# Placing the last two expert pairs' results with TensorE instead of a round trip through DRAM, with gates applied per slot and outputs stored by tile

### Which function is being tuned?

```
g_prob = softmax(x @ wg + bg);  g_w, g_idx = top_k(g_prob, 1)
e_w, e_idx = top_k(softmax(logits of that group), 2);  e_w = e_w / sum(e_w)
y = sum over the token's two experts e of  g_w * e_w[e] * (silu(x @ w_gate[e]) * (x @ w_up[e])) @ w_down[e]
ctx = ctx + mc[5] * y          # gate row of the context tokens
lat = lat + ms[5] * y          # gate row of the latent tokens
```

### What does the change do?

1. The two engines' half copies into two `YS` buffers become two halves on VectorE into one buffer `YS`; pair 15 goes to a buffer of its own, `YLAST`. Each half is scaled with `SHARE` and, in the same instruction, multiplied with a gate row per slot, `GS`. `gates(i)` makes `GS` for pair i from the two groups' gate rows (the context row plus `LATENT` times the difference of the rows); `LATENT` says whether a slot's token is latent. ScalarE's `copy_y` is gone. VectorE's copy of pair i waits until scatter i-1 has landed.
2. Pairs 14 and 15 are not scattered. `hot` makes two one-hot matrices `HOT` (slots x 384 tokens) from `IDXF`, a float copy of the slots' tokens, and `place` lets TensorE multiply them with `YS` and `YLAST` into two banks per token tile: per tile four matmuls of 128x128x512. `add_placed` adds those banks to `X`.
3. `results_back` waits for fourteen scatters, and in layer 0 it stands ahead of the three weight blocks of layer 1. `combine` is two adds of rows of `YG` to `X`, with no gate; tile 0's stands ahead of pair 15's copy.
4. Every stream reads the overflow flag ahead of the pairs, and the waits for the end of the pairs and for the end of the fallback stand inside the branch.
5. GpSimd's loads after layer 0's pairs no longer stand behind two scatters; the gate rows of layer 1 wait for `placed`. `mod_free` is signalled after the third `add_placed`.
6. At the end each tile is scaled as soon as its norm is there, and SP stores it with a DMA of its own.

```diff
-        YS = [GATE[:, 0, q, :] for q in range(2)]
+        YS = GATE[:, 0, 0, :]
+        GS = GATE[:, 0, 1, :]
+        YLAST = cut(SET + 7168, (D,))
+        HOT = cut(SET + 8192, (LAST, TOK))
...
+        def token_banks(layer, t):
+            first = number[("hT", 1, t, 0)] if layer == 0 else 2 * t
+            return [(first + n) % BANKS for n in range(2)]
...
@@ SP
-                for q in range(2):
-                    sp.wait_ge(y_out[q], 16 * PAIRS // 2 * (layer + 1))
+                sp.wait_ge(y_out, 16 * PUTS * (layer + 1))
...
             pairs(0)
+            results_back(0)
             sp.wait_ge(y_filled, PAIRS - 1)
             for n in range(first1, first1 + RING):
                 load(n)
-            results_back(0)
...
+            for t in range(NT):
+                sp.wait_ge(out_ready, 6 + t)
+                out = O[0][0] if t == 0 else O[1][0, (t - 1) * P:t * P]
+                sp.dma_start(out, MIX[:, t, :]).then_inc(y_stored, 16)
@@ GpSimd
-                    scatter(i - 1)
-                scatter(PAIRS - 1)
+                    if i <= PUTS:
+                        scatter(i - 1)
...
-            for q in range(2):
-                pool.wait_ge(y_out[q], 16 * PAIRS // 2)
+            pool.wait_ge(placed, NT)
@@ TensorE
+            def place(layer):
+                B = PAIRS * layer
+                pe.wait_ge(hot_ready, layer + 1)
+                for t in range(NT):
+                    for k in range(LAST):
+                        for n, b in enumerate(token_banks(layer, t)):
+                            pe.wait_ge(y_copied, B + PAIRS if k or b in (5, 6) else B + PAIRS - 1)
+                            y = (YS, YLAST)[k][:, n * 512:(n + 1) * 512]
+                            last = nc.tensor.matmul(banks[b][:, :], HOT[:, k, t * P:(t + 1) * P], y,
+                                                    start=(k == 0), stop=(k == LAST - 1))
+                    last.then_inc(placed, 1)
@@ every stream
-                pe.wait_ge(pairs_over, layer + 1)
-                with pe.If(overflow(pe)):
+                with pe.If(over[0]):
+                    pe.wait_ge(pairs_over, layer + 1)
@@ VectorE
+                def gates(i):
+                    v.scalar_tensor_tensor(out=GS, in0=GATE[:, 1, 1, :], scalar=LATENT[:, i:i + 1], in1=GATE[:, 1, 0, :],
+                                           op0=ALU.mult, op1=ALU.add).then_inc(gates_ready, 1)
+                    dve.wait_ge(gates_ready, B + i + 1)
                 def copy_y(i):
                     dve.wait_ge(y_filled, B + i + 1)
-                    if i >= 2:
-                        dve.wait_ge(y_out[i % 2], 16 * (PAIRS // 2 * layer + i // 2))
-                    v.tensor_scalar(YS[i % 2][:, 0:512], banks[5][:, :], SHARE[:, i:i + 1], None, ALU.mult).then_inc(y_copied["v"], 1)
+                    y = YS if i + 1 < PAIRS else YLAST
+                    if i + 1 < PAIRS:
+                        at_least(dve, y_out, 16 * (PUTS * layer + i))
+                    for n in range(2):
+                        cs = slice(n * 512, (n + 1) * 512)
+                        ins = v.scalar_tensor_tensor(out=y[:, cs], in0=banks[5 + n][:, :], scalar=SHARE[:, i:i + 1], in1=GS[:, cs],
+                                                     op0=ALU.mult, op1=ALU.mult)
+                    ins.then_inc(y_copied, 1)
...
                 for i in range(PAIRS):
                     activate(i)
                     if i:
                         copy_y(i - 1)
                     if i + 1 < PAIRS:
                         copy_x(i + 1)
+                    if i == PAIRS - 2:
+                        hot()
+                    if i:
+                        dve.wait_ge(y_copied, B + i)
+                    gates(i)
+                combine(layer, 0)
                 copy_y(PAIRS - 1)
...
             def combine(layer, t):
                 dve.wait_ge(y_back[t], 16 * (layer + 1))
-                y1, y2 = YG[:, t, :], YG[:, NT + t, :]
-                link(v.tensor_tensor(y1, y1, y2, ALU.add))
-                link(v.tensor_tensor(y1, y1, GATE[:, 1, 0 if t == 0 else 1, :], ALU.mult))
-                link(v.tensor_tensor(X[:, t, :], X[:, t, :], y1, ALU.add))
+                for j in range(2):
+                    link(v.tensor_tensor(X[:, t, :], X[:, t, :], YG[:, j * NT + t, :], ALU.add))
+
+            def add_placed(layer, t):
+                dve.wait_ge(placed, NT * layer + t + 1)
+                for n, b in enumerate(token_banks(layer, t)):
+                    cs = slice(n * 512, (n + 1) * 512)
+                    ins = v.tensor_tensor(X[:, t, cs], X[:, t, cs], banks[b][:, :], ALU.add)
+                link(ins)
                 dve.sem_inc(to_act, 1)
...
                 if layer:
-                    combine(0, 0)
+                    add_placed(0, 0)
                     combine(0, 1)
                     normalised(0)
+                    add_placed(0, 1)
                     combine(0, 2)
-                    dve.sem_inc(mod_free, 1)
                     modulated("hT", 1, 0)
                     normalised(1)
+                    add_placed(0, 2)
+                    dve.sem_inc(mod_free, 1)
...
-            for t in range(NT):
-                combine(1, t)
+            add_placed(1, 0)
+            combine(1, 1)
             dve.wait_ge(final_in, 16)
+            final(0)
+            add_placed(1, 1)
+            combine(1, 2)
+            final(1)
+            add_placed(1, 2)
+            final(2)
```

More of the change, by code:

```diff
@@ L18 @@
 SETS = 3
+LAST = 2
+PUTS = PAIRS - LAST
 CAP = 64
@@ L398, in build @@
         stored = sem("stored")
+        y_stored = sem("y_stored")
         out_ready = sem("out_ready")
@@ L416, in build @@
         y_filled = sem("y_filled")
-        y_copied = {"v": sem("y_copied_v"), "a": sem("y_copied_a")}
-        y_out = [sem(f"y_out{i}") for i in range(2)]
+        y_copied = sem("y_copied")
+        y_out = sem("y_out")
+        hot_ready = sem("hot_ready")
+        gates_ready = sem("gates_ready")
+        placed = sem("placed")
         y_back = [sem(f"y_back{i}") for i in range(NT)]
@@ L514, in _ @@
         def _(sp):
+            over = [None]
             def load(n):
@@ L571, in load_expert @@
                     sp.dma_start(every_dn, wd(layer, e)).then_inc(F[f"dn_in{q}"], 16)
-                sp.wait_ge(pairs_over, layer + 1)
-                with sp.If(overflow(sp)):
+                with sp.If(over[0]):
+                    sp.wait_ge(pairs_over, layer + 1)
                     load_expert(0, 0, None)
@@ L1170, in _ @@
                 assign(layer)
+                over[0] = overflow(pe)
                 pairs(layer)
                 every_expert(layer)
+                place(layer)
         @block.scalar
@@ L1307, in pairs @@
                     copy_act(i)
-                copy_y(PAIRS - 1)
             def every_expert(layer):
                 F = fb[layer]
-                act.wait_ge(pairs_over, layer + 1)
-                with act.If(overflow(act)):
+                with act.If(over[0]):
+                    act.wait_ge(pairs_over, layer + 1)
                     with act.Fori(0, EXPERTS // 2) as i:
@@ L1442, in _ @@
                 done(nc.scalar.activation(RT[:, 256:280], RT[:, 256:280], ACT.Exp))
+                act.wait_ge(idx_ready, layer + 1)
+                over[0] = overflow(act)
                 pairs(layer)
@@ L1728, in copy_x, with hot @@
                     v.tensor_copy(XGT[:, 4:8, :], banks[1][:, :].rearrange("p (c n) -> p c n", c=4)).then_inc(xt_ready["v"], 1)
+                def hot():
+                    for k in range(LAST):
+                        for t in range(NT):
+                            ins = v.tensor_scalar(HOT[:, k, t * P:(t + 1) * P], ktab[:, 0:P], float(t * P),
+                                                  IDXF[:, PUTS + k:PUTS + k + 1], ALU.add, ALU.is_equal)
+                    ins.then_inc(hot_ready, 1)
                 copy_x(0)
+                dve.wait_ge(mod_gate_in, 32 * (2 * layer + 2))
+                link(v.tensor_tensor(GATE[:, 1, 1, :], GATE[:, 1, 1, :], GATE[:, 1, 0, :], ALU.subtract))
                 for i in range(PAIRS):
@@ L1760, in chain @@
                     dve.wait_ge(F["chain"], chained[0])
-                dve.wait_ge(mod_gate_in, 32 * (2 * layer + 2))
-                with dve.If(overflow(dve)):
+                with dve.If(over[0]):
+                    chain(v.tensor_tensor(GATE[:, 1, 1, :], GATE[:, 1, 1, :], GATE[:, 1, 0, :], ALU.add))
                     chain(v.memset(YACC, 0.0))
```

45 lines of the change are left out of this document (18 added, 27 removed).

### What does the profiler show before the change?

One profiled execution on the slowest core, in us unless ns is written; L12 is line 12 of the kernel. 1 busy time (PEld: TensorE's weight loads), 2 busy tenths in 40 slices (PEclk: granted clock), 3 DMA queues, 4 the chain that ended last, 5 costly groups with the idle time before them and its releaser, 6 DMA issues.

```text
span 1284.7 us, 14061 instructions
## 1 busy us (share of the span) xinstructions
PE 1004.2 (78%) x5638; PEld 565.0 (44%) x5638; DVE 438.6 (34%) x973; ACT 239.8 (19%) x512; POOL 108.8 (8%) x137
## 2 busy tenths in 40 slices
PE   4899799966679759988787079999995699788870
PEld 3455544756574433333333054566645333333320
DVE  1336202467882431111110244888424211111114
ACT  2043002222310301111111121233212011111111
POOL 0400000000000001111101200000000011111110
PEclk8899998887789859998989579999996699989995
DMA  9655774482539509999995821003366299999934
GB/s 361 202 203 190 282 294 149 165 278 85 196 133 392 231 25 367 424 424 426 425 425 241 304 65 52 0 1 131 138 256 245 85 391 425 423 426 426 424 153 158
DMA packets 84276, 321.90 MB, mean 251 GB/s; under 512 B 10448, under 2 KB 14032, under 8 KB 59376
## 3 DMA queue, kind: packets, MB, share of 16 engines
q1 hardware_dynamic: 67680, 287.29, 56.2%
q0 software_dynamic: 14752, 28.86, 6.5%
q10 hardware_dynamic: 1776, 4.81, 0.9%
HBM read 313.26 MB, written 28.62 MB: 266 GB/s over the span
## 4 chain that ended last, share of the span: by engine, by line
PE 54%; DMA 25%; DVE 14%; issue 3%; ACT 1%; SPq 1%; POOL 0%; DVEq 0%; ACTq 0%; POOLq 0%; PEldq 0%
PE bank L739 24%; DMA ARENA<-in_moe_w_up 16%; PE bank L975 10%; PE bank L995 4%; DMA ARENA<-h_dram,ARENA 4%; PE bank L826 3%; PE bank L847 2%; PE bank L765 2%; PE bank L1095 2%; DMA ARENA<-in_even_w_in 2%; PE bank L747 2%; PE bank L874 1%; DMA ARENA<-y_dram 1%; DMA ARENA<-in_mod_w 1%; PE bank L964 1%
## 5 line engine op out<-in xcount | busy, mean ns | idle before, releaser
L975 PE MATMUL bank<-ARENA 128*64 128x512 f32 x1024 | 251.3, 647 | 61.4 <-DMA ARENA<-in_moe_w_up 53.5
L739 PE MATMUL bank<-ARENA,hT 128*128 128x512 f32 (+3 forms) x480 | 188.2, 553 | 10.3 <-DMA ARENA<-in_even_w_in 7.1
L975 PEld LDWEIGHTS bank<-ARENA 128*64 128x64 f32 x1024 | 83.5, 149 | 207.5 <-issue 192.2
L739 PEld LDWEIGHTS bank<-ARENA,hT 128*128 128x128 f32 x480 | 92.7, 195 | 101.0 <-issue 81.1
L1718 DVE TENSOR_TENSOR ARENA<-bank,ARENA 128x256 f32<-128x256 f32 x32 | 13.6, 424 | 311.4 <-ACT ARENA L1280 311.4
L995 PE MATMUL bank<-ARENA 128*64 128x512 f32 x512 | 115.8, 592 | 1.2 <-ACT ARENA L1297 1.2
L995 PEld LDWEIGHTS bank<-ARENA 128*64 128x64 f32 x512 | 39.8, 137 | 70.4 <-issue 68.7
L739 PE MATMUL bank<-hT,ARENA 128*128 128x384 f32 x192 | 65.2, 502 | 6.1 <-DVE hT L1844 5.4
L765 PE MATMUL bank<-ARENA,cond 128*32 128x128 f32 x1536 | 53.2, 297 | 18.0 <-DMA ARENA<-in_mod_w 16.8
L1280 ACT ACTIVATE ARENA<-bank 128x256 f32<-128x256 f32 x32 | 12.3, 383 | 290.3 <-PE bank L975 290.3
L641 POOL DMA_INDIRECT y_dram<-GATE,ARENA x32 | 31.9, 997 | 385.6 <-PE bank L964 249.6
(11 more groups left out here) (283 smaller groups left out, 1076.1 us busy)
## 6 DMA issues: line engine op xcount, KB each, us to landing
ARENA<-in_moe_w_gate SPq DMA_DIRECT2D x32, 2048.0 KB, 24.8
ARENA<-in_moe_w_up SPq DMA_DIRECT2D x32, 2048.0 KB, 30.6
ARENA<-in_moe_w_down SPq DMA_DIRECT2D x32, 2048.0 KB, 24.7
ARENA<-in_mod_w SPq DMA_DIRECT2D x24, 2048.0 KB, 9.8
ARENA<-in_even_w_in SPq DMA_DIRECT2D x6, 2048.0 KB, 14.8
y_dram<-ARENA POOLq DMA_DIRECT2D x2, 3072.0 KB, 22.4
ARENA<-y_dram SPq DMA_DIRECT2D x6, 1024.0 KB, 10.1
GATE<-mod_dram POOLq DMA_DIRECT2D x8, 512.0 KB, 6.3
```

Source lines behind the costliest of these rows:

```text
L739: last = nc.tensor.matmul(out, lhs(c), rhs(c), start=(c == 0), stop=(c == chunks - 1))
L975: last = nc.tensor.matmul(banks[2 + i % 2][64 * e:64 * e + 64, :], XGT[:, c, 64 * e:64 * e + 64], w[:, e, :, c, :], start=(c == 0), stop=( ...
```

### How fast was the old version?

| what | value |
|---|---|
| median of three runs | 1275.12 us |
| profiled execution | 1286.78 us, its span 1284.7 us, mean granted TensorE clock 0.881 |
| busy in the span | TensorE 1004.2 us, VectorE 438.6, ScalarE 239.8, GpSimd 108.8 |
| DMA | 321.90 MB, mean 251 GB/s |
| chain that ended last, by engine | TensorE 54%, DMA 25%, VectorE 14%, issue 3% |

### What was expected?

The prediction took weight bytes to bound the pair stage, with serial hand-overs of 43.9 and 36.8 us behind it. Gains 20.4 + 11.1 - 0.5 = 31.0 took the median 1275.12 to 1244 us; range 1235 to 1261.

### Faster or slower?

Faster: a run takes 2.9% less time than it did.

The kernel before took 1278.28 us (median of 4 runs, 1273.49 to 1284.06) and the changed one 1240.29 us (4 runs, 1237.88 to 1250.21), a ratio of 0.971 with a 95% interval of 0.966 to 0.976. In a later comparison the changed kernel took 1245.60 us (6 runs) against 1278.17 (11 runs): 0.976, interval 0.972 to 0.981. Over all runs taken together the medians are 1242.8 (10 runs) and 1275.8 (44 runs), 33 us apart. The forecast was 1244 us.

What follows compares the result with a forecast made beforehand.

Steps and rivals of the forecast that it cites:

- sum of 31.0: Whole kernel: gains of 20.4 us in layer 0 and 11.1 at the end, less 0.5 for small added work.
- Hand-over of layer 0: From layer 0's last down product to layer 1's projections: projections start at 732.2 instead of 752.6, gain 20.4 us.
- The working up to copy 15: Layer 0, VectorE: copy 14, gates 15, two adds of tile 0, then copy 15 ending at 710.7, product done at 708.77.
- three matmuls follow copy 15: Layer 0, TensorE: tile 0's placement has three matmuls left after pair 15's copy, 2.6 us, ending at 713.3.
- the branch stalls: Rival: a code-fetch stall of 2.7 us on TensorE and VectorE in both layers, 10.8 us, time 1255; chance 0.08.
- TensorE's branch can run under 3.7 us of queued products: Argument against stalling: TensorE can take the branch over the fallback while 3.7 us of down products are queued.
- the trace shows none above 1.00 us: Argument against stalling: the earlier trace has no branch stall longer than 1.00 us.
- the rival of half gain: Placement slow or fed late: low clock adds 10.4 us per layer, time 1263; chance of 1252 to 1262.4: 0.18.
- End: Layer 1, last down product to span end: final scaling at 1266.6, then 7.0 us of store, end 1273.6; gain 11.1.
- Pair stage: Both layers' expert pairs: longer copies hidden by queued weight transfers; cost 0 to 4 us, taken as 0.
- What rides along: Around layer 0's hand-over: later layer 1 weights and earlier router loads delay y by nothing to 2.6 us; taken as nothing.
- That y would come back early: Layer 0: with 5.28 us of load, tile 0's y is back at 703.6, before 706.8 when needed; no deduction taken.

Runs made afterwards that it cites:

- experiment 2: Changed kernel with SyncE issuing layer 1's three weight blocks only after the first tile is placed, the branch kept: 1245.65 us, one run.
- experiment 5: Changed kernel with the three stores by tile issued by GpSimd instead of SyncE: 1250.02 us, one run.
- experiment 6: Kernel before with only the stores by tile issued on SyncE: 1270.98 us (10 runs), 0.993 of before.
- experiment 3: Changed kernel with each pair's gate row made one stage earlier, ahead of that pair's copy: 1243.29 us (4 runs), 0.974 of before.
- experiment 4: Changed kernel with SyncE issuing layer 1's three weight blocks ahead of the load of y: 1260.18 us (7 runs), 0.988 of before.
- experiment 7: Kernel before with SyncE issuing the load of y ahead of layer 1's weight blocks, all scatters kept: 1276.22 us, one run.
- 8: Changed kernel with only pair 15 placed and pair 14 scattered like the others: 1264.41 us (10 runs), 0.991 of before.
- 9: Changed kernel with gate rows one stage earlier and layer 1's weights issued after the first placed tile: 1242.86 us (6 runs), 0.975 of before.

### Why was the prediction right?

The time (1240 and 1246 against 1244) and the main mechanism held: two scatters and the wait for y left the path of both layers, and the two rebuilt stages gave 33.4 us against a sum of 31.0. The sum came this close partly by luck: layer 0 gave less than its term and the end more. The terms, one by one.

- **Hand-over of layer 0: forecast a gain of 20.4, measured 17.9 and 19.6.** The working up to copy 15 was right: y was back in time, copy halves took 0.746 us on the mean (0.7 taken), the placed adds 1.21 to 1.30 (1.4), no transfer stood in front of VectorE, and copy 15 ended 1.5 us after the last product (1.9). The step that failed is "three matmuls follow copy 15": placement followed the branch, 2.44 us after the last product. This is the rival "the branch stalls", which the forecast held at 0.08, with 2.7 us as the price of one. Its mechanism was right on one engine in one layer, and wrong in the other three places: TensorE's branch in layer 1 took 0.36 us under 3.65 us of products, and VectorE's took 0.07 in both layers. Without the branch the hand-over is 22.98 us, against 23.4 forecast.
- **Against that rival** the forecast held two things. That TensorE's branch can run under 3.7 us of queued products is right: it begins with them in both layers. But in layer 0 it is longer than its cover, 5.84 us beside the weights of layer 1, which SyncE issues from 693.08 on, and 3.58 without them (experiment 2). And "the trace shows none above 1.00 us" was a misreading: that was ScalarE's idle time alone. The trace of before had TensorE's branch in layer 0, 6.11 us long, hidden because TensorE had nothing to do. With that row the price would have been 6.11 less 3.65 of cover, 2.5 us, in one place.
- **Low clock: the rival of half gain happened for four records.** They took 3.53 us instead of 1.9 in one profile of the changed kernel, and not in the other. The forecast priced this for all 24 of each layer.
- **End: forecast 11.1, measured 15.5.** The last scaling ended 18.4 us after the last product (18.7 forecast). The mis-sized term is what follows: 7.0 forecast, 3.0 measured. The forecast carried the 4.7 us behind the last bytes over from the earlier trace rows as if any store had them; experiment 5 shows that they come with the issue from GpSimd, and experiment 6 that 8.0 us go where SyncE stores.
- **Pair stage: forecast 0, measured +2.1 and -2.8** in one profile, 0.0 and -2.8 in the other: no change that stands out of the spread. The single y buffer held nothing up: VectorE's copies waited for the down product alone, 2.54 us at a time. GpSimd's slower issues were not foreseen, and cost nothing that shows (experiment 3).
- **What rides along** was right in the main: neither the router's small loads, now issued at 679 to 685, nor the later weights made VectorE or a projection wait. What the weights did hold up is the branch. That y would come back early, which the forecast took without a deduction, was its largest assumption: 13.5 us with SyncE's order the other way (experiment 4).

Of the gain in layer 0, the order of SyncE is worth 7.9 us without placement (experiment 7), and placement with the old order brings 4.4 (43.90 to 39.53, experiment 4): together 12.3, in one kernel 17.9 (from single profiles; the two of the changed kernel differ by 1.7). Each needs the other, since y can only go early when the last pairs need no scatter.

### What carries over to other kernels?

A serial trip through memory at the end of a stage goes away only if everything else that it brought back is there already, so the load behind it must be moved up and issued ahead of the next stage's weights; price that order as a term of its own. Look for a branch in front of the first instruction of a stage, and read its own row in the trace, on every engine, also where it is hidden now. Then cover it with queued work, or hold back the transfers that lengthen it for the few us (experiment 2); moving it ahead of the stage was not tried here. Whether bytes still move at the end of a span tells a queue's own tail from the size of the store.

### What did the runs show of the hardware?

- **A branch waited for its code, and the code waited behind data.** In layer 0 TensorE's branch took 5.8 to 6.4 us in the seven profiles in which the engines were full of weights or filling with them (before, the changed kernel twice, experiments 3 to 6), and 3.3 to 3.7 in the four in which they were empty or running empty (experiments 2, 7, 8 and 9). Inside each of them lies one packet of 16 KB of the instruction queue that the trace calls q8, by its times TensorE's. It begins 3.4 to 4.1 us after the branch beside full engines and 0.9 to 1.3 us after it otherwise; from the packet's start to the branch's end pass 2.3 to 2.6 us in all eleven. So the load acts on the time until the packet starts. The Trainium skill (Runtime: NRT & Kernel Launch, Instruction fetch mechanics) states that a taken branch outside the fetched pages waits for a DMA of its target; the rows of layer 0 agree, and add the price. In layer 1 the same branch takes 0.36 to 0.44 us with full and with empty engines, and no packet lies inside it; whether its target was already there, no run shows. What passes in the 1.4 to 1.5 us between the packet's end and the branch's is open too.
- **A VectorE row with two SBUF operands held up GpSimd's indirect issue.** In the changed kernel, VectorE's gate row and GpSimd's scatter issue beside it:

```profile
513.53 1.27 DVE L1751 SCALAR_TENSOR_TENSOR GATE<-GATE,ARENA 128x1024 f32<-128x1024 f32 x1
```

```profile
513.82 1.87 POOL L663 DMA_INDIRECT y_dram<-GATE,ARENA  x1 [12.44 <-DVE GATE L1762]
515.99 1.01 POOL L658 DMA_INDIRECT ARENA<-h_dram,ARENA  x1 [0.31 <-issue]
```

  The issue that begins within the row ends 0.9 us after the row (514.80), the next one takes its usual 1.01. The Trainium skill (SBUF — State Buffer, Who interferes with whom) says that a VectorE instruction with two SBUF inputs contends with a GpSimd instruction that reads SBUF; the row agrees, and experiment 3, in which the same rows lie elsewhere, has the issues back at 1.0 to 1.1 us on the mean. A VectorE row of the same length with one SBUF operand was not tried.
- **The end of a store depends on the engine that issues it:** 3.0 us from the last scaling to the end of the span from SyncE, 10.4 from GpSimd, for the same 0.5 MB tile.
